# First w_down blocks in the places of finished gate/up pairs; a quarter's sums and weighting on VectorE

## The diff under test

- Blocks 1 to 8 of w_down are loaded by two transfers of 2 MB into the places of gate/up pairs 18 and 19, once these are done; block 0 keeps its place in `spare`, and blocks 10 to 17 go into `yT` after the last up matmul. The x1 quarters for those two places are loaded after the blocks there are used.
- The last blocks of a quarter (three; eight in the last quarter) run tile by tile: all of one row tile's matmuls, then the next. Before, this was the last block alone (nine blocks in the last quarter). The places of these blocks come free when the quarter ends.
- The sums with x1 and the weighting by g_final, for the first three quarters, move from GpSimd to VectorE. GpSimd only issues loads in this phase.

```diff
@@ -1606,6 +1606,8 @@
             tot = sb("tot", [128, 8], F32, ph)
         f_gt2 = sem("f_gt2")
 
+        f_wd, F_WD0 = h_wm[0:2], 48
+
 
         yflat = h2T[:].rearrange("p a b -> p (a b)")
 
@@ -1614,8 +1616,21 @@
 
         def wdslot(k):
             i = k % WD
-            t = spare[:, 1024:2048].bitcast(BF16) if i == 0 else yflat[:, (i - 1) * 2048:i * 2048]
+            if 1 <= k < WD:
+                t = hflat[:, (k - 1) * 2048:k * 2048]
+            else:
+                t = spare[:, 1024:2048].bitcast(BF16) if i == 0 else yflat[:, (i - 1) * 2048:i * 2048]
             return t.rearrange("p (f c) -> p f c", c=512)
+
+        BLOCKWISE = (8, 8, 8, 3)
+
+        def block_used(eng, k):
+
+            dc, fb = k // 11, k % 11
+            if fb < BLOCKWISE[dc]:
+                eng.wait_ge(f_use, sum(BLOCKWISE[:dc]) + fb + 1)
+            else:
+                eng.wait_ge(f_down, 8 * (dc + 1))
 
         gfin = [spare[:, i * 512:(i + 1) * 512] for i in range(2)]
         f_x1 = [sem("f_x1%d" % i) for i in range(4)]
@@ -1628,9 +1643,12 @@
             for dc in range(2):
                 sp.dma_start(out=gfin[dc], in_=g_final[0:1, dc * 512:(dc + 1) * 512].partition_broadcast(128)).then_inc(f_gfin[dc], 16)
             sp.wait_ge(n_spill, 128)
-            for dc in range(4):
-
-                sp.wait_ge(f_up, 4 * (NPAIR - NSLOT + dc) + 4)
+            for dc in (2, 3, 0, 1):
+
+                if dc < 2:
+                    block_used(sp, 4 * dc + 4)
+                else:
+                    sp.wait_ge(f_up, 4 * (NPAIR - NSLOT + dc) + 4)
                 sp.dma_start(out=x2(dc), in_=x1d[:, dc, :, :]).then_inc(f_x1[dc], 16)
             for dc in range(2, 4):
                 sp.wait_ge(f_g, 8 * (dc - 1))
@@ -1649,31 +1667,17 @@
-            for k in range(44):
+            for i in range(2):
+                pool.wait_ge(f_up, 4 * (NPAIR - NSLOT + i) + 4)
+                pool.dma_start(out=hflat[:, 8192 * i:8192 * i + 8192].rearrange("p (f c) -> p f c", c=512),
+                               in_=wdv[:, 4 + 16 * i:20 + 16 * i, 0:512]).then_inc(f_wd[i], 16)
+            for k in (0,) + tuple(range(WD, 44)):
                 dc, fb = k // 11, k % 11
-                if k in (17, 28, 39):
-                    f_gps_sums(pool, dc - 1)
-                if k >= WD:
-                    dcu, fbu = (k - WD) // 11, (k - WD) % 11
-                    if fbu == 10:
-                        pool.wait_ge(f_down, 8 * (dcu + 1))
-                    else:
-                        pool.wait_ge(f_use, 10 * dcu + fbu + 1)
-                elif 0 < k:
+                if WD < k < 2 * WD:
                     pool.wait_ge(f_up, 2 * NF)
+                elif k > 0:
+                    block_used(pool, k - WD)
                 pool.dma_start(out=wdslot(k), in_=wdv[:, fb * 4:(fb + 1) * 4, dc * 512:(dc + 1) * 512]).then_inc(late_w[k % WD], 16)
-
-        def f_gps_sums(pool, dc):
-            pool.wait_ge(f_x1[dc], 16)
-            for tt in range(8):
-                n = 8 * dc + tt
-                pool.wait_ge(f_tD, n + 1)
-                pool.tensor_tensor(out=x2(dc)[:, tt, :], in0=x2(dc)[:, tt, :], in1=sg[n % 3][:], op=ALU.add).then_inc(f_x2, 1)
-            pool.wait_ge(f_gfin[dc % 2], 16 * (dc // 2 + 1))
-            for tt in range(8):
-                n = 8 * dc + tt
-                pool.wait_ge(n_sq, n + 9)
-                pool.tensor_tensor(out=x2(dc)[:, tt, :], in0=x2(dc)[:, tt, :], in1=gfin[dc % 2], op=ALU.mult).then_inc(f_g, 1)
 
         def f_actv(act):
             for n in range(2 * NF):
@@ -1704,38 +1708,52 @@
                 dve.tensor_tensor(out=actT[:, f, hc * 512:(hc + 1) * 512], in0=ps[4 + n % 4], in1=sg[n % 2][:], op=ALU.mult).then_inc(f_act, 1)
             dve.wait_ge(f_act, 2 * NF)
             dve.wait_ge(f_gt2, 16)
-            for n in range(24):
-                dc, tt = n // 8, n % 8
-                dve.wait_ge(f_down, n + 1)
-                if n >= 3:
-                    dve.wait_ge(f_x2, n - 2)
-                dve.tensor_tensor(out=sg[n % 3][:], in0=ps[tt], in1=gt2[:, dc * 512:(dc + 1) * 512], op=ALU.mult).then_inc(f_tD, 1)
-            dve.wait_ge(f_x1[3], 16)
-            dve.wait_ge(f_gfin[1], 32)
             c = dve_own.on(dve)
 
             def go(ins):
                 c.then(ins)
                 c.settle()
-            dve.wait_ge(f_x2, 24)
-            for tt in range(8):
-                n = 24 + tt
+
+            def summed(n):
+
+                dc, tt = n // 8, n % 8
+                x = x2(dc)[:, tt, :]
+                dve.wait_ge(f_down, n + 1)
+                dve.tensor_tensor(out=sg[n % 3][:], in0=ps[tt], in1=gt2[:, dc * 512:(dc + 1) * 512], op=ALU.mult).then_inc(f_tD, 1)
+                dve.wait_ge(f_x1[dc], 16)
+                dve.wait_ge(f_tD, n + 1)
+                dve.tensor_tensor(out=x, in0=x, in1=sg[n % 3][:], op=ALU.add).then_inc(f_x2, 1)
+
+            def weighted(n):
+
+                dc, tt = n // 8, n % 8
+                x = x2(dc)[:, tt, :]
+                dve.wait_ge(f_gfin[dc % 2], 16 * (dc // 2 + 1))
+                dve.wait_ge(n_sq, n + 9)
+                dve.tensor_tensor(out=x, in0=x, in1=gfin[dc % 2], op=ALU.mult).then_inc(f_g, 1)
+
+            def finished(tt):
+
                 r = tot[:, tt:tt + 1]
                 x = x2(3)[:, tt, :]
-                dve.wait_ge(f_down, n + 1)
-                dve.tensor_tensor(out=sg[n % 3][:], in0=ps[tt], in1=gt2[:, 1536:2048], op=ALU.mult).then_inc(f_tD, 1)
-                dve.wait_ge(f_tD, n + 1)
-                dve.tensor_tensor(out=x, in0=x, in1=sg[n % 3][:], op=ALU.add).then_inc(f_x2, 1)
-                dve.wait_ge(n_sq, n + 9)
+                dve.wait_ge(n_sq, 24 + tt + 9)
                 go(dve.tensor_reduce(out=r, in_=ss3[:, 4 * tt:4 * tt + 4], axis=mybir.AxisListType.X, op=ALU.add))
                 dve.tensor_scalar(out=r, in0=r, scalar1=1.0 / D, scalar2=EPS, op0=ALU.mult, op1=ALU.add).then_inc(n_ms, 1)
                 dve.wait_ge(n_root, tt + 9)
                 dve.reciprocal(out=r, in_=r).then_inc(f_r, 1)
                 dve.wait_ge(f_r, tt + 1)
                 go(dve.scalar_tensor_tensor(out=x, in0=x, scalar=r, in1=gfin[1], op0=ALU.mult, op1=ALU.mult))
-                dve.wait_ge(f_g, 24)
                 x = x2(2)[:, tt, :]
                 dve.tensor_scalar(out=x, in0=x, scalar1=r, scalar2=None, op0=ALU.mult).then_inc(f_ot, 1)
+            for n in range(24):
+                summed(n)
+                if n >= 1:
+                    weighted(n - 1)
+            weighted(23)
+            dve.wait_ge(f_gfin[1], 32)
+            for tt in range(8):
+                summed(24 + tt)
+                finished(tt)
 
         def f_pe(pe):
             for w in range(NPAIR):
@@ -1756,7 +1774,10 @@
                                  start=(fb == 0 and fi == 0), stop=(fb == 10 and fi == 3))
 
             def arrived_wd(k):
-                pe.wait_ge(late_w[k % WD], 16 * (k // WD + (2 if k % WD < 4 else 1)))
+                if 1 <= k < WD:
+                    pe.wait_ge(f_wd[(k - 1) // 4], F_WD0 + 16)
+                else:
+                    pe.wait_ge(late_w[k % WD], 16 * (k // WD + (2 if k % WD == 0 else 1 if k % WD < 4 else 0)))
 
             def bank_free(dc, tt):
                 if dc == 0:
@@ -1765,31 +1786,26 @@
                     pe.wait_ge(f_tD, 8 * (dc - 1) + tt + 1)
 
             for dc in range(4):
-                for fb in range(11 if dc < 3 else 2):
+                nb = BLOCKWISE[dc]
+                for fb in range(nb):
                     arrived_wd(11 * dc + fb)
-                    if fb in (0, 10):
-
+                    if fb == 0:
                         for tt in range(8):
-                            if fb == 0:
-                                bank_free(dc, tt)
+                            bank_free(dc, tt)
                             for fi in range(4):
                                 mm = down(dc, fb, fi, tt)
-                            if fb == 10:
-                                mm.then_inc(f_down, 1)
                     else:
                         for fi in range(4):
                             for tt in range(8):
                                 mm = down(dc, fb, fi, tt)
-                    if fb < 10:
-                        mm.then_inc(f_use, 1)
-
-            for tt in range(8):
-                for fb in range(2, 11):
-                    if tt == 0:
-                        arrived_wd(33 + fb)
-                    for fi in range(4):
-                        mm = down(3, fb, fi, tt)
-                mm.then_inc(f_down, 1)
+                    mm.then_inc(f_use, 1)
+                for tt in range(8):
+                    for fb in range(nb, 11):
+                        if tt == 0:
+                            arrived_wd(11 * dc + fb)
+                        for fi in range(4):
+                            mm = down(dc, fb, fi, tt)
+                    mm.then_inc(f_down, 1)
 
         with nc.Block() as block:
```

## The computation

```python
f = (jax.nn.silu(h @ w_gate[l]) * (h @ w_up[l])) @ w_down[l]
x = x + gt2 * f
...
def rmsnorm(x, g):
    xf = x.astype(jnp.float32)
    y = xf * lax.rsqrt(jnp.mean(xf * xf, axis=-1, keepdims=True) + EPS)
    return (y * g.astype(jnp.float32)).astype(x.dtype)
...
return rmsnorm(x, g_final)
```

## Where the time went without the edit

| | us |
|---|---|
| the two timed executions | 2263.27 and 2449.99 |
| the profiled execution's own time | 2251.66 |
| its span (slowest core) | 2250.1 |
| spans of its cores | 2226.7 to 2250.1 |
| TensorE busy in the span | 1824.3 (81%) |
| VectorE, ScalarE, GpSimd busy | 796.9, 618.2, 464.3 |
| down matmuls on the chain of waits (L1755) | 12% |
| yT<-w_down DMAs on the chain | 1% |

### One profiled run, no edit

The page is one execution under the profiler, slowest core; times in us unless marked ns, Lnnn a source line. Parts: engine busy times, 40 slices in busy tenths (PEclk is TensorE's granted clock), DMA queues, the critical chain, the costliest instruction groups (busy, mean ns, idle before and its releaser), DMA issues.

```text
span 2250.1 us, 28505 instructions; the slowest of 8 cores (2226.7 to 2250.1 us)
## 1 busy us (share of the span) xinstructions
PE 1824.3 (81%) x10320; PEld 871.2 (39%) x10320; DVE 796.9 (35%) x1227; ACT 618.2 (27%) x1083; POOL 464.3 (21%) x447
## 2 busy tenths in 40 slices
PE   1548889996994555755478889999999999899987
PEld 0124455543552222322233334444444444344433
DVE  7367344403451388888346610000100000000013
ACT  1047366513562233433333310000000000011012
POOL 1000323212321053243134410000000000142240
PEclk8669999998997777877689989999999999999989
DMA  9993543216865567768875299555555541935635
GB/s 198 171 227 134 71 57 29 20 26 91 106 101 74 81 102 114 116 111 153 167 175 138 85 146 122 75 75 75 75 76 75 75 85 75 164 52 80 108 59 138
DMA packets 270314, 230.72 MB, mean 103 GB/s; under 512 B 90432, under 2 KB 248640, under 8 KB 263520
## 3 DMA queue, kind: packets, MB, share of 16 engines
q0 software_dynamic: 207216, 149.96, 47.7%
q1 hardware_dynamic: 62960, 78.93, 13.0%
HBM read 345.61 MB, written 23.10 MB: 164 GB/s over the span
## 4 chain that ended last, share of the span: by engine, by line
PE 64%; DMA 12%; DVE 11%; issue 4%; ACT 3%; SPq 2%; POOL 2%; POOLq 0%; DVEq 0%; another core or an unknown queue 0%; ACTq 0%
PE ps L1751 27%; PE ps L1755 12%; PE ps L664 6%; DMA hT<-w_mod 5%; PE ps L654 4%; DMA wbig<-w_mod 4%; PE ps L1243 3%; DVE yT L1158 3%; PE ps L173 3%; PE ps L1593 2%; SPq L861 1%; DMA yT<-w_down 1%; PE ps L704 1%; PE ps L683 1%; DVE CAst L1161 1%
## 5 line engine op out<-in xcount | busy, mean ns | idle before, releaser
L1751 PE MATMUL ps<-yT,hT 128*128 128x512 bf16 x2816 | 610.0, 380 | 1.5 <-ACTq L141 1.5
L1751 PEld LDWEIGHTS ps<-yT,hT 128*128 128x128 bf16 x2816 | 276.0, 98 | 335.3 <-issue 4.5
L1755 PE MATMUL ps<-yT,actT 128*128 128x512 bf16 x1248 | 279.6, 386 | 11.5 <-DMA yT<-w_down 11.5
L1704 DVE TENSOR_TENSOR actT<-ps,sg 128x512 bf16<-128x512 f32 x88 | 60.9, 692 | 553.6 <-PE ps L1751 553.6
L1683 ACT ACTIVATE sg<-ps 128x512 f32<-128x512 f32 x88 | 52.5, 597 | 547.7 <-PE ps L1751 547.7
L1755 PEld LDWEIGHTS ps<-yT,actT 128*128 128x128 bf16 x1248 | 123.0, 99 | 165.9 <-issue 23.1
L664 PE MATMUL ps<-hT,wkqs 128*128 128x512 bf16 x768 | 176.8, 384 | 0.0
L1243 PE MATMUL ps<-hT,wu 128*128 128x512 bf16 x512 | 127.9, 412 | 38.6 <-ACT uT L976 24.6
L360 POOL TENSOR_TENSOR spare<-spare,sinT 128x512 f32<-128x512 f32 x48 | 60.9, 1270 | 341.2 <-ACT spare L417 341.2
L654 PE MATMUL ps<-wbig,hT 128*128 128x512 bf16 x512 | 120.0, 395 | 5.9 <-DMA wbig<-w_in 4.0
L1430 POOL DMA_DIRECT2D hT<-w_gate x22 | 25.3, 1150 | 466.6 <-PE ps L1751 454.0
(11 more groups left out here) (293 smaller groups left out, 2419.2 us busy)
## 6 DMA issues: line engine op xcount, KB each, us to landing
wbig<-w_mod POOLq DMA_DIRECT2D x16, 2048.0 KB, 16.9
hT<-w_gate POOLq DMA_DIRECT2D x22, 1024.0 KB, 10.2
hT<-w_up POOLq DMA_DIRECT2D x22, 1024.0 KB, 14.5
yT<-w_down POOLq DMA_DIRECT2D x39, 512.0 KB, 11.5
hT<-w_mod POOLq DMA_DIRECT2D x8, 2048.0 KB, 31.7
wkqs<-w_in POOLq DMA_DIRECT2D x16, 512.0 KB, 7.3
yT<-xb SPq DMA_DIRECT2D x8, 1024.0 KB, 7.7
hT<-xb SPq DMA_DIRECT2D x32, 256.0 KB, 5.4
```

Source lines behind the costliest of these rows:

```text
L1704: dve.tensor_tensor(out=actT[:, f, hc * 512:(hc + 1) * 512], in0=ps[4 + n % 4], in1=sg[n % 2][:], op=ALU.mult).then_inc(f_act, 1)
L1751: mm = pe.matmul(ps[bank], lhsT=wt[:, kt, f2 * 128:(f2 + 1) * 128], rhs=h2T[:, kt, tsl], start=(kt == 0), stop=(kt == KT - 1))
L1755: return pe.matmul(ps[tt], lhsT=actT[:, 4 * fb + fi, tt * 128:(tt + 1) * 128], rhs=wdslot(11 * dc + fb)[:, fi, :], start=(fb == 0 and fi = ...
```

## Forecast, written ahead of the run

TensorE was taken as the bound; 8.0 + 11.2 - 1 = about 18 us saved gives 2234 us from 2251.7 profiled or 2245 from 2263 timed. Predicted 2238 us, range 2220 to 2262.

## Timing with the edit

New time over old: 0.9924, so faster.

| | before | after |
|---|---|---|
| median of the undisturbed timed executions, us | 2254.1 | 2238.6 |
| ratio, 95% interval | 1 | 0.9924 [0.9905, 0.9943] |
| profiled execution, us | 2251.66 | 2239.56 |
| down projection on a core, us: median (range over 8 cores) | 319.0 (317.5 to 324.1) | 304.1 (304.0 to 304.1) |
| idle of TensorE for w_down in it, us, range over the cores | 7.6 to 11.5 | 0 |

In some executions the cores of a die run at a lower granted clock; the medians leave those out. The ratio is 0.76% less time, about 17 us (13 to 21); the two medians differ by 15.5 us. It is the cleaner measure: the stages ahead of it end anywhere from 1898 to 1923 us on different cores of these two profiles.

The account below looks back on a forecast made before the run.

Parts of the forecast that it names:

- the larger half: Late in the down projection, 2160 to 2185: 11.2 us lost, to go once GpSimd's issues are freed from the sums.
- The bound and the price of a matmul: Down projection: TensorE bounds it, 233 matmuls fit into 50 us, so one costs 0.215 us.
- The first wait: Start of down projection, 1910 to 1930: w_down blocks issued after the last up matmul; 8.0 us lost, about 1 stays.
- The second wait: Late in down projection, 2160 to 2185: GpSimd adds and weights tiles before issuing blocks 39 to 43; 11.2 us lost.
- The step that failed: At blocks 39 to 43: freeing GpSimd's issues from the sums removes the wait and slow clock, 11.2 us.
- VectorE keeps up with a tile every 2.6 us: At a quarter's end: VectorE's three new passes take 2.1 us a tile, against 12 matmuls or 2.6 us.
- The prediction's way to a slower kernel: Three quarter turns: hand-overs stretch tiles, banks free late, clock falls, some 11 us each, about 2267 us; over 2% slower: 0.02.

## Review

### Why the prediction was right, and where its reason was wrong

The time came out as forecast: 2238 us predicted, 2238.6 us at the median, and a gain of 18 us predicted for about 17 measured (ratio 0.9924 [0.9905, 0.9943]; the medians differ by 15.5 us). The main cause is that TensorE no longer waits for w_down in the down projection, which on the slowest profiled core went from 324.1 to 304.1 us and on the median core from 319.0 to 304.1. But the prediction gave the credit for the larger half to the wrong part of the change. That the time agrees within 1 us is in part luck: 2238 lies between a sum from the profiled execution (2234) and one from a single timed execution of 2263 us (2245), and this turned out to be the slowest of eight, whose median is 2254.1.

- **The bound and the price of a matmul.** That TensorE bounds this stage, at 0.215 us for a matmul, held: 1408 matmuls took 304.1 us, or 0.216 us each, while VectorE was busy 13.20 us of a 50 us stretch, for 5.53 us before.
- **The first wait: 8.0 us lost right after the start of the down projection, of which 7 go.** Somewhat small for the slowest core: the changed kernel without the early blocks lost 8.0 us there. The loss doesn't end with the 20 us that the prediction summed: on its core 1.0 us more went in the 30 us behind them (135 matmuls, clock 0.96). Over the cores the loss was 6.4 to 8.0 us on half of them, but only 2.1 to 2.8 us on the other half, 4.6 us at the median. One core's figure served all the same, because the cores that reach the down projection last, and so set the kernel's time, are the ones that lost the more: in the kernel before, three of these four took 320.3 us, 16.2 us more than after, and the fourth, which the prediction used, 20.0 us more.
- **The second wait: 11.2 us lost late in the down projection, where GpSimd issues blocks 39 to 43 after its sums.** The size was right: with the early blocks alone put into the kernel before, that is with this wait left, the median core took 314.4 us against 304.1, or 10.3 us.
- **The step that failed: that the second wait goes because GpSimd's issues are freed from the sums.** With the sums put back on GpSimd in the changed kernel, the down projection took 305.3 us, 1.2 us more. With only the longer tile-by-tile tails put into the kernel before, sums on GpSimd, it took 309.6 us at the median, 9.4 us less, and at blocks 39 to 43 a wait of about 1 us was left. The mechanism exists, but it doesn't pay: with early blocks and short tails, the move of the sums left no wait for w_down, but put about 7 us of waits for banks in its place, and the down projection went only from 314.4 to 312.5 us. The tails do it by time: the last quarter runs three whole blocks ahead of its tail for two, so blocks 39 to 43 are wanted about 6 us later, and the third quarter's tail lets GpSimd work the tiles off as they come, so they are issued 2.6 us earlier against the tail. Both were in the diff; the prediction counted the tails only as more room for VectorE.
- **VectorE keeps up with a tile every 2.6 us.** Right: it sat idle for 0.50 us before most tiles, at least 0.15 us before each at the third quarter's end. The tails are also what allows the move. With the old tails and the sums on VectorE the down projection took 312.5 us: VectorE spends 2.0 us on a tile where TensorE finishes one in 0.86 us, and banks come free late at each of the three turns. The prediction's way to a slower kernel was of this kind, banks free late at three turns, and its 11 us a turn were too many: (312.5 - 304.1) / 3 = 2.8 us, at a granted clock of 1.00. Even this kernel was faster than the one before (ratio 0.9936 [0.9912, 0.9961]).
- **The parts added up.** With the sums on GpSimd: early blocks alone 4.6 us, tails alone 9.4 us, both together 319.0 - 305.3 = 13.7 us. The move of the sums adds 1.2 us to that.

The Trainium skill, GPSIMD Engine Reference, section 3.1 (Elementwise), has an add of two float32 tensors of 2,048 columns take 1.96 times as long on GpSimd as on VectorE. With 512 columns it is 1.27 against 0.69 us here, or 1.8 times, so the trace roughly agrees. That did not decide the move: at tiles 2.6 us apart GpSimd's adds of 1.27 us kept pace, and the faster engine was worth 1.2 us of 304.

At both waits the granted clock fell, but it cost differently. At the first, the slowest core of the kernel without early blocks idled 4.9 us and lost 8.0 us. At the second, with the early blocks alone, TensorE idled 6.6 us and lost 10.8 us on one core; of this 9.9 us is the lateness of the last block, which had not landed before, and about 0.9 us the eight matmuls behind it at a lower clock (2.74 us for 1.89). In the kernel before, four matmuls took 1.86 us right after the wait of 3.05 us, against 1.03 us at the full rate. The Trainium skill, TensorE: Matmul & The Clock Gate, section "HAM oscillation — how this bites in real kernels", tells of DMA waits between short bursts of matmuls after which TensorE starts at its lower clock. The second wait of the kernel before agrees, with a granted clock of 0.73 in its 25 us; with the early blocks alone, the first four matmuls after a wait of 2.90 us still took 1.02 us, and the next four, after 1.66 us more, 1.87 us.

### What to carry to other kernels

When an engine waits for a load that another engine issues late, compare the time of the issue with the time at which the data is first read: reordering the matmuls, so that the data is read later and the sums in front of the issue are done earlier, left only about 1 us of the wait here, while the issuing engine kept its sums. A diff with several parts needs the lead (issue to first use) worked out for each part alone before the gain is credited to one. And a tail worked tile by tile sets the rate at which the engines behind it must keep up: 2.6 us a tile suited either engine; at 0.86 us VectorE kept banks (7 us of waits), and GpSimd issued its loads 2.6 us later.

### What the runs showed of the hardware that was not expected

- Single short waits left the granted clock alone; one long wait, or several in a row, lowered it. One wait of 1.9 to 2.7 us left it at 1.00 (without the early blocks, four cores), and so did two waits of 0.98 us four matmuls apart (36 matmuls in 10 us, with the short tails and the sums on VectorE). One wait of 4.93 us took it to 0.93 in the 30 us behind it. Bursts of four between waits of 2.90, 1.66 and three times about 0.7 us took it to 0.74 (44 matmuls in 20 us, with the early blocks alone):

```profile
2165.00:2185.00 20.00, 13.42 (x44) 4.39 (x43) 1.70 (x4) 1.35 (x3) 2.33 (x4) 0.74 0.81 131
```

- The first wait for w_down, 32 matmuls into the down projection, differed by core in one execution of the kernel before: 1.88 to 1.98 us of idle on four cores and 4.56 to 5.75 us on the other four. The four that waited longer are the four whose down projection starts last (1910.9 to 1917.0 us, against 1897.6 to 1907.2); the same holds in both other kernels that load these blocks late. Why they wait longer is not shown. In the changed kernel all eight cores come to about 304.1 us.
